# One-hot keys of the odd gate maps: a subtraction and a product on GpSimd and a Relu on ScalarE in place of comparisons, and a transposed read of the maps

## The chip, the core and the metric

The kernel runs on one core of one Trainium2 chip. The metric is the time of one execution on the device, in microseconds (us).

## The reference

Two transformer blocks in float32, one after the other, over 256 tokens of width 1024. Each ends in a PEER layer: every token scores 8 heads x 2 halves x 128 keys, keeps the 16 best (key 1, key 2) pairs of each head, so 128 of 16384 experts, and sums these experts' outputs by gate. The part that matters here:

```python
e = i1 * N_KEYS + i2
gate = jax.nn.softmax(best, axis=-1)
u = u_exp[e]
v = v_exp[e]
act = jax.nn.gelu(jnp.einsum("thkd,td->thk", u, xb))
return jnp.einsum("thk,thkd->td", (gate * act).astype(xb.dtype), v)
```

## The kernel before

It is written by hand for each engine, with its own instruction order and semaphores. Weights stream from memory on SyncE's queue into a ring `raw`; ScalarE rounds each half to `hi`, VectorE makes `lo = raw - hi`, and TensorE multiplies three products of halves (`hi*hi`, `hi*lo`, `lo*hi`).

The experts aren't gathered. A stage `u` computes the activation of all 16384 experts for all 256 tokens into `dense`, laid out as [key 2 on the partitions, key 1 `i`, token `t`], with `t` innermost (256 values), while VectorE picks the best keys. A stage `v` then multiplies all of `dense` with all output rows. Between the two stands the gate map stage, once in each block, which multiplies `dense` by a map that holds each chosen expert's gate and zero elsewhere:

- `chosenT` holds for each token (column) its 128 chosen key-1 numbers, key-2 numbers and gates on the partitions.
- For each token a one-hot matrix `onehot` [choice, key 1] and a one-hot matrix `gatehot` [choice, key 2] scaled by the gate are made, each 128x128. Their product on TensorE (L660) sums over the choices and is the token's map.
- A map buffer `j` (there are MAPS = 4, each a PSUM bank) takes 4 tokens; 16 rounds `g` of 4 buffers cover the 256 tokens, so 64 maps, 32 even and 32 odd, in each stage.
- VectorE makes all of `gatehot` before scaling (L1318) and `onehot` of the even buffers (L1314), each as one comparison of 128x512, and applies the maps to `dense` (`apply`, L1326). Its order is apply(0), one-hots of 0, apply(1), one-hot of 1, and so on, one round ahead.
- GpSimd makes `onehot` of the odd buffers, one comparison of 128x128 for each token (L401).
- ScalarE multiplies each token's `gatehot` by its gate (L936), four of 128x128 for a buffer.

An odd `onehot` buffer is free again when TensorE has made its map (`wmap`), a PSUM map when it has been applied (`w_done`). Stage `v` starts when all 64 maps are applied. `chosenT` and the one-hots lie in SBUF.

Of the kernel before, what the change touches and what calls it, by code (L numbers as in the profile page):

```python
# [26 lines left out]
ALU = mybir.AluOpType  # L27
ACT = mybir.ActivationFunctionType
AX = mybir.AxisListType

P = 128
# [15 lines left out]
MAPS = 4  # L47
# [87 lines left out]
def two_blocks_kernel(nc, xT_in, memT_in, cols_in, front1, front2, u1, v1, u2, v2, biasA_in, gatew_in, keys_in,  # L135
                      ada_in, c_in, out):
    with ExitStack() as ctx:
# [3 lines left out]
        def sem(name):  # L141
            return ctx.enter_context(nc.semaphore(name))
# [12 lines left out]
        ones = sb("ones", [P, P])  # L155
        blockones = sb("blockones", [P, P])
        iota = sb("iota", [P, P])
# [19 lines left out]
        def cut(at, *dims):  # L177
# [10 lines left out]
        dense = big[:, :].rearrange("p (i t) -> p i t", t=T)  # L188
# [49 lines left out]
        chosenT = chosen[:, :, :, :].rearrange("p a b c -> p a (b c)")  # L238
        flat = scores[:, :, :, :].rearrange("p a b c -> p (a b c)")
        onehot = flat[:, 0:2048].rearrange("p (b t n) -> p b t n", b=MAPS, t=4)  # L240
# [6 lines left out]
        maps = [ps[:, b, :] for b in (6, 7, 0, 1)]  # L247
# [47 lines left out]
        top_done, gate_sub, gate_exp, gate_done = (sem(n) for n in (  # L295
            "topk_done", "topgate_sub", "topgate_exp", "topgate_done"))
        ch_tr, ch_t = sem("chosen_transposed"), sem("chosen_copied")
        hot_even, hot_odd = sem("one_hots_i1_even"), sem("one_hots_i1_odd")
        hot2, hot_gate = sem("one_hots_i2"), sem("one_hots_gated")
        wmap, w_done = sem("gate_map"), sem("gate_map_applied")  # L300
# [5 lines left out]
        def is_static(v):  # L306
            return isinstance(v, int)
# [70 lines left out]
        @block.gpsimd  # L378
        def _(pool):
            n = [0]  # L380

            def link(ins):
                n[0] += 1
                ins.then_inc(pool_chain, 1)
                pool.wait_ge(pool_chain, n[0])

            def select(view, pattern, base, mult, fill, op=ALU.is_ge):
                return pool.affine_select(out=view, in_=view, compare_op=op, fill=fill, base=base, pattern=pattern,
                                          channel_multiplier=mult)

            def one_hots(b):

                pool.wait_ge(ch_t, b)

                for g in range(64 // MAPS):
                    for j in range(1, MAPS, 2):
                        if g:
                            pool.wait_ge(wmap, 64 * (b - 1) + MAPS * (g - 1) + j + 1)
                        for t in range(4):
                            tok = 4 * MAPS * g + 4 * j + t  # L400
                            ins = pool.tensor_scalar(onehot[:, j, t, :], iota[:, :], chosenT[:, 0, tok:tok + 1], None,  # L401
                                                     ALU.is_equal)
                        ins.then_inc(hot_odd, 1)

            link(pool.memset(ones[:, :], 1.0))
            link(pool.memset(zeros[:, :], 0.0))
            link(pool.memset(eps[:, :], EPS))
            link(pool.memset(ident[:, :], 0.0))
            link(select(ident[:, :], [[-1, P]], 0, 1, 1.0, ALU.not_equal))

            link(pool.memset(blockones[:, :], 0.0))
            for b in range(2):
                link(pool.memset(blockones[64 * b:64 * b + 64, 64 * b:64 * b + 64], 1.0))
            link(pool.iota(iota[:, :], pattern=[[1, P]], base=0, channel_multiplier=0,
                           allow_small_or_imprecise_dtypes=True))
            link(pool.memset(upad[:, :, :], 0.0))
            pool.engine_nop().then_inc(consts, 1)

            pool.wait_ge(bias_in_s, 16)

            link(pool.tensor_scalar(biasA, biasA, 8.0, None, ALU.mult))
            for qt in range(QT):
                for half in range(2):
                    limit = CHUNK * (2 * qt + half + 1)
                    v = biasA[64 * half:64 * half + 64, :, qt, :]
                    link(select(v, [[0, 8], [-1, T]], limit - 1, 0, NEG))
            pool.engine_nop().then_inc(att_ready, 1)

            for h in range(4):
                pool.wait_ge(m_e, h + 1)  # L430
                select(mls_w[:, h % 2, :, :], [[-P, QT], [1, T]], 0, -1, 0.0).then_inc(m_mask, 1)
            one_hots(1)

            pool.wait_ge(w_done, 64)
            pool.dma_start(memT, memT_in).then_inc(mem_in_s, 16)
            pool.wait_ge(x_ready, 2)
            pool.dma_start(gw2, gatew_in[1]).then_inc(gw_in_s[1], 16)
            link(pool.iota(dist[:, :, :], pattern=[[P, QT], [-1, T]], base=0, channel_multiplier=1,
                           allow_small_or_imprecise_dtypes=True))
            pool.engine_nop().then_inc(swa_d, 1)  # L440
            pool.wait_ge(swa_d, 2)
            link(select(biasS, [[0, 8], [P, QT], [-1, T]], 0, 1, NEG))
            link(select(biasS, [[0, 8], [-P, QT], [1, T]], P - 1, -1, NEG))
            pool.wait_ge(fox_d, 1)
            link(select(biasF, [[0, 8], [P, QT], [-1, T]], 0, 1, NEG))
            pool.engine_nop().then_inc(att_ready, 1)

            pool.wait_ge(att["y"], len(ITEMS))
            pool.dma_start(keysB, keys_in[1]).then_inc(keys_in_s[1], 16)
            one_hots(2)  # L450


# [351 lines left out]
        def _(act):  # L804
# [113 lines left out]
            def experts(b):  # L918

                for c in range(8):  # L920
                    act.wait_ge(sc_ps, 8 * (b - 1) + c + 1)
                    act.activation(scores[:, c // 4, 4 * (c % 4):4 * (c % 4) + 4, :].rearrange("p a n -> p (a n)"),
                                   bw[c % 2], ACT.Copy).then_inc(sc_taken, 1)
                act.preload_act_table(ACT.Gelu_apprx_tanh if b == 1 else ACT.Gelu)
                run(f"u{b}", to(dense, ACT.Gelu_apprx_tanh if b == 1 else ACT.Gelu))
                act.wait_ge(gate_sub, b)
                g = chosen[:, 2, :, :].rearrange("p a b -> p (a b)")
                act.activation(g, g, ACT.Exp).then_inc(gate_exp, 1)
                act.wait_ge(ch_t, b)

                def gate_hots(g):
                    for j in range(MAPS):
                        act.wait_ge(hot2, g * MAPS + (64 * (b - 1) + j + 1))
                        for t in range(4):
                            tok = g * 4 * MAPS + (4 * j + t)
                            ins = act.activation(gatehot[:, j, t, :], gatehot[:, j, t, :], ACT.Copy,  # L936
                                                 scale=chosenT[:, 2, bass.ds(tok, 1)])
                        ins.then_inc(hot_gate, 1)

                gate_hots(0)  # L940
                with act.Fori(1, 64 // MAPS) as g:
                    gate_hots(g)
                r = RUNS[f"v{b}"]
                act.wait_ge(w_done, 64 * b)

                def body(g):
                    for j in range(GROUP):
                        u = g * GROUP + j
                        base = EXP_BLOCKS * (b - 1)

                        if is_static(g) and g == 0 and j < 2:
                            act.wait_ge(used, r.half0)
                        else:
                            act.wait_ge(used, u * 2 + (r.half0 - 2))
                        act.activation(act_hi[:, j % 2, :], dense[:, bass.ds(u, 1), :].rearrange("p a t -> p (a t)"),  # L955
                                       ACT.Copy).then_inc(ahi, 1)
                        for h in range(2):
                            weight_hi(r, g, j, h)

                groups(act, r, body)  # L960
# [38 lines left out]
            for c in range(2):  # L999
                ins = act.activation(tmp[:, 2 * c:2 * c + 2, :].rearrange("p a t -> p (a t)"), bx[c], ACT.Ln,  # L1000
                                     bias=eps[:, :], scale=1.0 / P)
# [30 lines left out]
                bias=cols[:, bass.ds(COLS["b_gate"][0] + u, 1)]))  # L1032
# [16 lines left out]
            for k, batch in enumerate(batches):  # L1049

                for i in batch:
                    src, mat, d, g, n = head_norm(i)
# [7 lines left out]
                for i in batch:  # L1060
                    n = head_norm(i)[4]
# [13 lines left out]
        def _(dve):  # L1075
# [196 lines left out]
            def experts(b):  # L1272
# [48 lines left out]
                def apply(g, j):  # L1321

                    n = g * MAPS + (64 * (b - 1) + j)
                    dve.wait_ge(wmap, n + 1)
                    d = dense[:, :, bass.ds(g * 4 * MAPS + 4 * j, 4)]
                    dve.tensor_tensor(d, maps[j].rearrange("p (t i) -> p i t", t=4), d, ALU.mult)\  # L1326
                        .then_inc(w_done, 1)

                for j in range(MAPS):
# [311 lines left out]
```

## Time and profile before

| | us |
|---|---|
| median of 3 runs (lowest to highest) | 2599.23 (2598.55 to 2607.07) |
| the profiled execution, its own time | 2607.07 |
| its span in the profile | 2605.0 |
| first gate map stage, 805.2 to 913.1 | 107.9 |
| second gate map stage, 2118.5 to 2225.8 | 107.3 |

PE is TensorE (PEld its weight loads), DVE VectorE, ACT ScalarE, POOL GpSimd. L401 is line 401 of the kernel. A group's row names line, engine, operation, written and read buffers, partitions x elements and count; then busy us and the mean ns of one; then the engine's idle time just before them and what ended it. A timeline row has start and length in us, and x2 means two instructions merged. `big` holds `dense`, `scores` the one-hots. In the table by stretch the pairs of numbers are busy us and instruction count, then follow TensorE's granted clock as a share of full speed, the DMA share and GB/s.

### The profile page before, as it was taken

Reading aid. Unit: us, or ns where it says so; the run is one execution under the profiler, and the core shown is the slowest. Engines: PE = TensorE matmul, PEld = TensorE weight load, DVE = VectorE, ACT = ScalarE, POOL = GpSimd, SP = SyncE. Lnnn points to the kernel's source line nnn. Section 1 sums busy time; section 2 is a strip of 40 time slices with the busy share of each in tenths; the row PEclk is TensorE's granted clock in tenths of the full one; section 3 lists DMA queues with packets and bytes.
Section 4 is the critical chain, followed back from the end, with each engine's and each line's share of the span. In section 5 each row is a group of like instructions: output and inputs, shape, how many; then the busy total and the mean of one; then the engine's idle time right before and its main releaser. Section 6 shows DMA issues by size and latency. Waiting matters only on the chain.

```text
span 2605.0 us, 53888 instructions
## 1 busy us (share of the span) xinstructions
PE 2330.1 (89%) x18096; PEld 2239.9 (86%) x18096; DVE 1741.7 (67%) x3632; ACT 1291.1 (50%) x2842; POOL 253.5 (10%) x286
## 2 busy tenths in 40 slices
PE   3887789999997699999889988799999976999998
PEld 3785579999996599999879946799999975999998
DVE  6665554888877955565633456638888869655555
ACT  3345244545556745455534554345555457545554
POOL 3000000000006900000010000000000049100000
PEclk7998789999998999999989979899999999999999
DMA  8761134555551055555434402345555520455554
GB/s 313 258 234 54 45 130 148 178 180 187 181 185 49 0 186 181 182 185 179 137 106 161 169 1 81 123 144 184 180 178 184 185 81 0 139 184 182 180 185 145
DMA packets 106072, 389.62 MB, mean 150 GB/s; under 512 B 12032, under 2 KB 12160, under 8 KB 105232
## 3 DMA queue, kind: packets, MB, share of 16 engines
q1 hardware_dynamic: 104688, 381.73, 42.8%
q10 hardware_dynamic: 992, 4.88, 0.5%
q0 software_dynamic: 320, 2.13, 0.2%
q8 instruction: 36, 0.59, 0.1%
q14 instruction: 36, 0.29, 0.0%
HBM read 387.64 MB, written 1.05 MB: 149 GB/s over the span
## 4 chain that ended last, share of the span: by engine, by line
PE 81%; POOL 8%; DVE 6%; ACT 3%; DMA 1%; issue 1%; SPq 0%; ACTq 0%; POOLq 0%; DVEq 0%
PE ps L533 19%; PE ps L502 16%; PE ps L497 16%; PE ps L499 15%; PE ps L537 9%; POOL scores L401 8%; DVE big L1113 1%; DMA big<-ada_in 1%; PE ps L612 1%; PE ps L592 1%; DVE act_lo L1166 1%; DVE lo L1090 1%; PE ps L602 1%; PE ps L640 1%; PE ps L491 1%
## 5 line engine op out<-in xcount | busy, mean ns | idle before, releaser
L827 ACT ACTIVATE hi<-raw 128x512 fp32r<-128x512 f32 x1356 | 776.2, 620 | 88.9 <-PE ps L502 87.1
L1090 DVE TENSOR_TENSOR lo<-raw,hi 128x512 fp32r<-128x512 f32 x844 | 551.7, 695 | 193.7 <-ACT hi L827 192.7
L497 PE MATMUL ps<-act_hi,hi 128*128 128x256 f32 x3376 | 557.6, 288 | 83.6 <-DVE act_lo L1166 41.8
L502 PE MATMUL ps<-act_hi,lo 128*128 128x256 f32 x3376 | 554.7, 287 | 26.1 <-DVE lo L1090 26.1
L497 PEld LDWEIGHTS ps<-act_hi,hi 128*128 128x128 f32 x3376 | 478.3, 197 | 90.2 <-DVE act_lo L1166 68.4
L499 PE MATMUL ps<-act_lo,hi 128*128 128x256 f32 x3376 | 553.4, 287 | 0.0
L533 PE MATMUL ps<-act_hi,hi 128*128 128x256 f32 x2048 | 513.9, 283 | 0.0
L533 PE MATMUL ps<-act_lo,hi 128*128 128x256 f32 x2048 | 513.5, 283 | 0.0
L502 PEld LDWEIGHTS ps<-act_hi,lo 128*128 128x128 f32 x3376 | 476.4, 196 | 28.9 <-DVE lo L1090 28.8
L499 PEld LDWEIGHTS ps<-act_lo,hi 128*128 128x128 f32 x3376 | 476.9, 196 | 0.0
L852 ACT ACTIVATE big<-ps 128x256 f32 (+1 forms) x354 | 135.8, 383 | 592.1 <-PE ps L502 592.1
L1358 DVE TENSOR_TENSOR lo<-raw,hi 128x512 fp32r<-128x512 f32 x512 | 329.8, 688 | 133.0 <-ACT hi L827 125.5
L533 PEld LDWEIGHTS ps<-act_lo,hi 128*128 128x128 f32 x2048 | 393.2, 192 | 0.1
L533 PEld LDWEIGHTS ps<-act_hi,hi 128*128 128x128 f32 x2048 | 393.2, 192 | 0.1
L537 PE MATMUL ps<-act_hi,lo 128*128 128x256 f32 x2048 | 329.2, 283 | 0.0
L401 POOL TENSOR_SCALAR scores<-iota,chosen 128x128 f32<-128x128 f32 x256 | 212.3, 848 | 1038.4 <-DVEq L1305 1038.4
L1344 DVE TENSOR_TENSOR act_lo<-big,act_hi 128x256 fp32r<-128x256 f32 x256 | 108.8, 425 | 300.4 <-ACT act_hi L955 300.4
L955 ACT ACTIVATE act_hi<-big 128x256 fp32r (+1 forms) x256 | 106.8, 417 | 368.1 <-PE ps L537 361.1
L537 PEld LDWEIGHTS ps<-act_hi,lo 128*128 128x128 f32 x2048 | 282.6, 192 | 0.0
L660 PE MATMUL ps<-scores 128*128 128x128 f32 x1024 | 137.2, 290 | 80.4 <-DVE big L1326 68.1
L660 PEld LDWEIGHTS ps<-scores 128*128 128x128 f32 x1024 | 125.4, 200 | 92.7 <-DVE big L1326 63.8
L936 ACT ACTIVATE scores<-scores,chosen 128x128 f32<-128x128 f32 x512 | 162.7, 390 | 55.1 <-DVE scores L1318 50.3
(176 smaller groups left out, 1361.5 us busy)
## 6 DMA issues: line engine op xcount, KB each, us to landing
raw<-u SPq DMA_DIRECT2D x256, 512.0 KB, 3.3
raw<-v SPq DMA_DIRECT2D x256, 512.0 KB, 3.4
raw<-front SPq DMA_DIRECT2D x166, 512.0 KB, 3.2
big<-ada_in SPq DMA_DIRECT2D x48, 512.0 KB, 5.5
big<-biasA_in ACTq DMA_DIRECT2D x1, 2048.0 KB, 10.2
xT<-xT_in ACTq DMA_DIRECT2D x1, 1024.0 KB, 9.4
big<-keys_in ACTq DMA_DIRECT2D x1, 1024.0 KB, 13.6
scores<-memT_in POOLq DMA_DIRECT2D x1, 1024.0 KB, 6.7
```

The costliest lines, as they stand in the source:

```text
L401: ins = pool.tensor_scalar(onehot[:, j, t, :], iota[:, :], chosenT[:, 0, tok:tok + 1], None, ALU.is_equal)
L497: pe.matmul(out_ap, hi_l(k), hi_r(k), start=(first and k == 0), stop=False, skip_group_check=True)
L499: pe.matmul(out_ap, hi_l(k), lo_r(k), start=False, stop=False, skip_group_check=True)
L502: mm = pe.matmul(out_ap, lo_l(k), hi_r(k), start=False, stop=(last and k == n - 1), skip_group_check=True)
L533: pe.matmul(acc[:, k0 + k, :], w[:, s, k, :], a[:, b, :], start=False, stop=False, skip_group_check=True)
L537: mm = pe.matmul(acc[:, k0 + k, :], lo[:, s, k, :], act_hi[:, b, :], start=False, stop=False, skip_group_check=True)
L660: mm = pe.matmul(maps[j][:, t * P:t * P + P], onehot[:, j, t, :], gatehot[:, j, t, :], start=True, stop=True)
L827: act.activation(hi[:, s, :, :], raw[:, rs, 4 * h:4 * h + 4, :], ACT.Copy).then_inc(hi_done, 1)
L852: return lambda u, p: act.activation(dst[:, bass.ds(u, 1), :].rearrange("p a t -> p (a t)"), p, func)
L936: ins = act.activation(gatehot[:, j, t, :], gatehot[:, j, t, :], ACT.Copy, scale=chosenT[:, 2, bass.ds(tok, 1)])
L1090: dve.tensor_tensor(lo[:, s, :, :], raw[:, rs, 4 * h:4 * h + 4, :], hi[:, s, :, :].bitcast(F32), ALU.subtract).then_inc(lo_done, 1)
L1358: dve.tensor_tensor(lo[:, s, :, :], raw[:, rs, 4 * h:4 * h + 4, :], hi[:, s, :, :].bitcast(F32), ALU.subtract).then_inc(lo_done, 1)
```

## The change

GpSimd makes an odd `onehot` buffer in two instructions of 128x512: `d = iota - key`, then `d * d` in place, which waits for the first by the new semaphore `hot_d`. ScalarE turns it into the one-hot by `Relu(1 - d*d)` in place, ahead of the gate multiplications of that buffer, behind the new semaphore `hot_sq`; `hot_odd`, for which TensorE waits, now comes from ScalarE. GpSimd's rounds become a loop with waits on register values. `apply` walks `dense` and the map with the tokens outside and key 1 inside, instead of key 1 outside and the 4 tokens inside.

```diff
--- before.py
+++ after.py
@@ -295,6 +295,7 @@
         top_done, gate_sub, gate_exp, gate_done = (sem(n) for n in (
             "topk_done", "topgate_sub", "topgate_exp", "topgate_done"))
         ch_tr, ch_t = sem("chosen_transposed"), sem("chosen_copied")
+        hot_d, hot_sq = sem("one_hot_distances"), sem("one_hot_squares")
         hot_even, hot_odd = sem("one_hots_i1_even"), sem("one_hots_i1_odd")
         hot2, hot_gate = sem("one_hots_i2"), sem("one_hots_gated")
         wmap, w_done = sem("gate_map"), sem("gate_map_applied")
@@ -392,15 +393,22 @@
 
                 pool.wait_ge(ch_t, b)
 
-                for g in range(64 // MAPS):
+                def body(g):
                     for j in range(1, MAPS, 2):
-                        if g:
-                            pool.wait_ge(wmap, 64 * (b - 1) + MAPS * (g - 1) + j + 1)
-                        for t in range(4):
-                            tok = 4 * MAPS * g + 4 * j + t
-                            ins = pool.tensor_scalar(onehot[:, j, t, :], iota[:, :], chosenT[:, 0, tok:tok + 1], None,
-                                                     ALU.is_equal)
-                        ins.then_inc(hot_odd, 1)
+                        n = g * (MAPS // 2) + (32 * (b - 1) + j // 2)
+                        if not is_static(g):
+                            pool.wait_ge(wmap, g * MAPS + (64 * (b - 1) + j - MAPS + 1))
+                        key = chosenT[:, 0, bass.ds(g * 4 * MAPS + 4 * j, 4)]
+                        pool.tensor_tensor(onehot[:, j, :, :], iota[:, :].unsqueeze(1).broadcast_to([P, 4, P]),
+                                           key.unsqueeze(2).broadcast_to([P, 4, P]), ALU.subtract)\
+                            .then_inc(hot_d, 1)
+                        pool.wait_ge(hot_d, n + 1)
+                        pool.tensor_tensor(onehot[:, j, :, :], onehot[:, j, :, :], onehot[:, j, :, :], ALU.mult)\
+                            .then_inc(hot_sq, 1)
+
+                body(0)
+                with pool.Fori(1, 64 // MAPS) as g:
+                    body(g)
 
             link(pool.memset(ones[:, :], 1.0))
             link(pool.memset(zeros[:, :], 0.0))
@@ -930,6 +938,11 @@
 
                 def gate_hots(g):
                     for j in range(MAPS):
+                        if j % 2:
+
+                            act.wait_ge(hot_sq, g * (MAPS // 2) + (32 * (b - 1) + j // 2 + 1))
+                            act.activation(onehot[:, j, :, :], onehot[:, j, :, :], ACT.Relu, bias=ones[:, 0:1],
+                                           scale=-1.0).then_inc(hot_odd, 1)
                         act.wait_ge(hot2, g * MAPS + (64 * (b - 1) + j + 1))
                         for t in range(4):
                             tok = g * 4 * MAPS + (4 * j + t)
@@ -1322,8 +1335,8 @@
 
                     n = g * MAPS + (64 * (b - 1) + j)
                     dve.wait_ge(wmap, n + 1)
-                    d = dense[:, :, bass.ds(g * 4 * MAPS + 4 * j, 4)]
-                    dve.tensor_tensor(d, maps[j].rearrange("p (t i) -> p i t", t=4), d, ALU.mult)\
+                    d = dense[:, :, bass.ds(g * 4 * MAPS + 4 * j, 4)].rearrange("p i t -> p t i")
+                    dve.tensor_tensor(d, maps[j].rearrange("p (t i) -> p t i", t=4), d, ALU.mult)\
                         .then_inc(w_done, 1)
 
                 for j in range(MAPS):
```

## Rows read from the trace of the kernel before

**Rows 1.** The page: busy shares, and the chain that ended last by line.

```profile
PE 2330.1 (89%) x18096; PEld 2239.9 (86%) x18096; DVE 1741.7 (67%) x3632; ACT 1291.1 (50%) x2842; POOL 253.5 (10%) x286
...
PE ps L533 19%; PE ps L502 16%; PE ps L497 16%; PE ps L499 15%; PE ps L537 9%; POOL scores L401 8%; DVE big L1113 1%; DMA big<-ada_in 1%; PE ps L612 1%; PE ps L592 1%; DVE act_lo L1166 1%; DVE lo L1090 1%; PE ps L602 1%; PE ps L640 1%; PE ps L491 1%
```

**Rows 2.** By stretch: start, end, length; then PE, PEld, DVE, ACT, POOL busy us.

```profile
805.20:913.10 107.90, 69.65 (x513) 64.06 (x514) 101.14 (x160) 81.25 (x256) 106.45 (x128) 0.94 0.00 0
...
2118.50:2225.80 107.30, 67.63 (x513) 61.73 (x514) 101.20 (x159) 81.43 (x256) 105.88 (x128) 0.97 0.00 0
```

**Rows 3.** Groups of instructions from 805.2 to 913.1 us, by shape.

```profile
L936 ACT ACTIVATE scores<-scores,chosen 128x128 f32<-128x128 f32 x256 | 81.3, 390 | 27.9 <-DVE scores L1318 25.9
...
L1318 DVE TENSOR_TENSOR scores<-iota,chosen 128x512 f32<-128x512 f32 x64 | 46.0, 722 | 0.0
L1326 DVE TENSOR_TENSOR big<-ps,big 128x512 f32 x60 | 41.2, 686 | 4.6 <-PE ps L660 2.4
```

**Rows 4.** Timeline of one pair of maps: start, length, engine, line.

```profile
849.88 0.68 DVE L1326 TENSOR_TENSOR big<-ps,big 128x512 f32 x1
850.10 1.28 ACT L936 ACTIVATE scores<-scores,chosen 128x128 f32<-128x128 f32 x4
850.49 0.68 DVE L1314 TENSOR_TENSOR scores<-iota,chosen 128x512 f32<-128x512 f32 x1
...
850.66 2.05 PE L660 MATMUL ps<-scores 128*128 128x128 f32 x16 [1.23 <-DVE big L1326]
851.09 0.78 DVE L1318 TENSOR_TENSOR scores<-iota,chosen 128x512 f32<-128x512 f32 x1
851.96 0.69 DVE L1326 TENSOR_TENSOR big<-ps,big 128x512 f32 x1
852.01 2.65 ACT L936 ACTIVATE scores<-scores,chosen 128x128 f32<-128x128 f32 x8 [0.63 <-DVE scores L1318]
...
853.16 0.69 DVE L1326 TENSOR_TENSOR big<-ps,big 128x512 f32 x1
```

**Rows 5.** Timeline of the same pair, GpSimd's instructions one by one.

```profile
850.41 1.14 POOL L401 TENSOR_SCALAR scores<-iota,chosen 128x128 f32<-128x128 f32 x1
...
851.53 0.79 POOL L401 TENSOR_SCALAR scores<-iota,chosen 128x128 f32<-128x128 f32 x1
...
852.31 0.60 POOL L401 TENSOR_SCALAR scores<-iota,chosen 128x128 f32<-128x128 f32 x1
...
852.89 0.83 POOL L401 TENSOR_SCALAR scores<-iota,chosen 128x128 f32<-128x128 f32 x1
```

**Rows 6.** Timeline at 48 to 66 us and at 112 us, VectorE and GpSimd.

```profile
48.69 10.77 POOL L421 TENSOR_SCALAR big<-big 128x4096 f32<-128x4096 f32 x1 [43.49 <-DMA big<-biasA_in]
...
50.74 7.54 DVE L1090 TENSOR_TENSOR lo<-raw,hi 128x512 fp32r<-128x512 f32 x1 [1.70 <-ACT hi L827]
...
59.61 10.86 POOL L388 TENSOR_SCALAR_AFFINE_SELECT big<-big 64x2048 f32<-64x2048 f32 x4
...
59.95 2.95 DVE L1113 CUSTOM_DVE_ANT_0 big<-big 128x1024 f32<-128x1024 f32 x1
...
62.83 2.95 DVE L1113 CUSTOM_DVE_ANT_0 big<-big 128x1024 f32<-128x1024 f32 x1
...
112.59 1.22 DVE L1113 CUSTOM_DVE_ANT_0 big<-big 128x1024 f32<-128x1024 f32 x1
```

**Rows 7.** GpSimd's select of 128x512, group over the whole span.

```profile
L388 POOL TENSOR_SCALAR_AFFINE_SELECT big<-big 128x512 f32<-128x512 f32 x4 | 2.5, 620 | 218.1 <-ACT big L994 218.1
```

**Rows 8.** ScalarE's table loads of one line, group over the whole span.

```profile
L928 ACT ACT_TABLE_LOAD x2 | 2.6, 1283 | 0.0
```

**Rows 9.** ScalarE's activations with a bias column, timeline at 1521 us.

```profile
1520.94 2.40 ACT L1056 ACTIVATE big<-ps,eps 128x512 f32<-128x512 f32 x4
```

**Rows 10.** VectorE's small copies by shape, groups over the whole span.

```profile
L1293 DVE COPY gsum<-chosen 128x16 f32<-128x16 f32 x2 | 0.3, 168 | 0.0
...
L1503 DVE COPY g_col<-ps 128x16 f32<-128x16 f32 x1 | 0.2, 173 | 0.5 <-PE ps L584 0.5
```

## The prediction

> **What bounds the kernel now.** I read first the page's shares and the chain by line [rows 1]. TensorE is busy 89% of the span, but the chain that ended last holds 8% of GpSimd time, all of it on L401, the line that the change rewrites. The table by stretch [rows 2], cut at L401's first and last instructions, isolates the two gate-map stages: 805.2 to 913.1 us and 2118.5 to 2225.8 us, 107.9 and 107.3 us, 215.2 us together. DMA moves nothing there, and the expert stage behind each starts only when the last map has been applied, so a microsecond of a stage is a microsecond of the kernel.
>
> Inside the stage two engines are full: GpSimd 106.4 of 107.9 us, VectorE 101.1. ScalarE has 81.3, TensorE 69.6. One pair of maps (an even and an odd one, 8 tokens) recurs 32 times per stage. In its rows [rows 4] VectorE's five instructions start at 849.88, 850.49, 851.09, 851.96 and (behind a step of 0.60) 852.56; 853.16 is the next pair's first: a period of 3.28 us. Four steps are 0.60 to 0.61 us; one is 0.87, behind the L1318 that took 0.78 instead of 0.68 us. So VectorE works 3.0 us and loses 0.27. ScalarE's eight gate multiplications take 2.65 us, then it waits 0.61 to 0.63 us. GpSimd's comparisons start 1.12, 0.78 and 0.58 us apart (850.41, 851.53, 852.31, 852.89) [rows 5]; the fourth step makes up the 3.28.
>
> Those uneven steps of equal instructions are the key: they follow VectorE's instructions with two SBUF inputs (L1314, L1318; L1326 reads PSUM and SBUF). The 850.41 comparison starts just before the L1314 at 850.49 and is late by 0.54 us, about that instruction's length; then the L1318 behind it is the long one. Elsewhere the same is plain [rows 6]. GpSimd's 10.77 us multiplication of the bias begins at 48.69; a VectorE subtraction of two SBUF tensors that starts at 50.74 takes 7.54 us, where the same shape takes 0.68 [rows 4]. Then selects and VectorE's ADA products alternate: a product takes 2.95 instead of 1.22 us, the starts are 2.88 apart, which is 1.15 us for one product plus 1.73 for one select. They take turns; they don't share. 1.73 us for 2048 elements is 0.845 ns per element read.
>
> **The change part by part.** (1) Removed: four GpSimd comparisons of 128x128 per odd map. The undisturbed one steps 0.58 us, so 2.3 us of own work per pair, and 3.28 with its waits for VectorE [rows 5].
>
> (2) Added on GpSimd: a subtraction and an in-place product, each 128x512 from two SBUF inputs, the second behind the first's semaphore. No two-input GpSimd row exists. Below: a select of 128x512 takes 0.62 us, holding its read for 0.43 by 0.845 ns per element [rows 6, 7]. A reading of both operands in turn at that pace gives 2 x 0.43 = 0.87. Above: the bias multiplication, 10.77 us for 4096 elements, is 2.63 ns per element, or 1.35 us for 512; the subtraction that it held ended at 58.28, so it went on at 57.60, 8.91 us after the multiplication's start: a hold of 2.18 ns per element, 1.11 us for 512 [rows 6]. Arithmetic with a two-operand read should lie near that row, not near the select: I take 1.1 us held and 1.25 us from start to start. For the semaphore to itself I allow 0.1 us. Its own work is then 2.6 us per pair, above the 2.3 before, and its hold 2.2 us; before, the one hold visible is the 0.27 us that VectorE lost per pair plus parts that met nothing.
>
> GPSIMD Engine Reference, section Elementwise — side-by-side cycle accounting, of the Trainium skill gives 4497 ns for a two-input addition of 2048 elements; an estimate from it is 1.12 us for 512 plus a fixed part; with 1.15 in place of my 1.25 the sum would stay within 3 us of mine. No run here shows it yet.
>
> (3) What the hold does on VectorE. Per pair VectorE has three two-input one-hots (1.8 us) that must take turns with 2.2 us of GpSimd: 4.0 us at least. If every hold falls fully in front of a one-hot, 3.0 + 2.2 = 5.2. VectorE's order is apply, one-hot, one-hot, apply, one-hot. When GpSimd gets its turn after a one-hot, two times of three an apply follows, which covers 0.6 of the 1.1 (0.5 lost); one time of three another one-hot follows (1.1 lost): 0.7 on average, 1.4 for two holds, 4.4 us. GpSimd waits for its buffer at times and may miss the bad slot (1.0 lost, 4.0). I take 4.3 us per pair: 1.03 more than 3.28 (rounded), x 32 = 33 us per stage, 66 for both.
>
> (4) ScalarE gets one Relu of 128x512 with a bias column per odd map. Four 128x512 activations with a bias column take 2.40 us together, 0.60 each, and one alone shows about 0.7 [rows 9]. ScalarE then works 2.65 + 0.6 = 3.25 us per pair: its idle 0.63 is filled, nothing is over. In a 4.3 us pair that is covered by VectorE; without that cover it leaves 3.25 as a floor, so this edit alone forbids a gain. Copy and Relu need no new table if both are in the loaded one. Were there a load at each switch, two per pair, of 1.28 us each [rows 8], would add 2.6 x 64 = 166 us. But ScalarE goes from L928's Exp to L936's Copy, and of L936's 27.9 us of idle time in a stage 25.9 are VectorE's [rows 3], which leaves no room for loads there; Relu is as plain a function, and I give that no chance of its own.
>
> (5) The apply is transposed: PSUM is read in sequence instead of 512 bytes apart, and dense, read and written before in runs of four tokens, now steps 1 KB from element to element. The PSUM part has nothing to give: L1326's mean of 686 ns [rows 3] is that of a one-hot, 0.68, which reads no PSUM [rows 4]. For SBUF, the one strided row is L1293, 16 values 64 bytes apart in 168 ns, against 173 for a contiguous copy of 16 values [rows 10]. I take zero; above, twice the time per element makes its step 1.2 us instead of 0.60. Since an apply overlaps a GpSimd hold, that adds less than 2 x 0.6: VectorE works 1.8 + 2.4 = 4.2 with the holds mostly beneath it, 4.3 to 4.7.
>
> (6) The GpSimd loop replaces unrolled code, waits take register values; VectorE's and ScalarE's loops over the maps are of that kind now, and their steps of 0.60 and 2.65 us for eight [rows 4] have no gap for it. Nothing. Behind the stage, the memT load on GpSimd's queue starts later, but its consumer is a whole expert stage away.
>
> Sum: the profiled execution took 2607.07 us (span 2605.0), 7.8 above the median of 2599.23. 2607 + 66 = 2673 for it, 2599 + 66 = 2665 against the median.
>
> **The rivals.** (A) The new GpSimd instructions are cheap, near the select: hold 0.43 each. Then 1.8 + 0.87 is below VectorE's 3.0, and ScalarE's 3.25 rules: -0.03 x 64 = -2, 2597 to 2605. For it: GpSimd does run 128x512 in 0.62. Against: only the select does; both arithmetic rows (0.58 us for 128 elements, 2.63 ns per element) are over twice as slow.
>
> (B) The latency ring. An odd one-hot buffer is reused every four maps, two pairs, 6.55 us. Its ring was four comparisons and TensorE, 3.28 + 1.02 and its semaphores, about 4.5 us. Now: subtraction 1.25, 0.1, product 1.25, 0.1, Relu 0.7, four gate multiplications 1.28 (they stand behind the Relu in ScalarE's order), TensorE 1.02 (half of the 2.05 of a pair), the other semaphores 0.2: 5.9 us, plus up to 1.3 when ScalarE is in another map's four: 7.2, or 3.6 per pair [rows 4]. If turns cost little this decides: +0.32 x 64 = 20 us at most, 2602 to 2620; a hold of 0.87 gives about as much (1.8 + 1.74 = 3.54).
>
> (C) Faster. The chain names GpSimd as what ends last. If an instruction takes under about 0.9 us, GpSimd falls off the chain, VectorE's 0.27 us gap closes to 3.0 us per pair, and ScalarE keeps up only if its multiplications pack at the 0.30 us step of a group of four [rows 4] throughout (8 x 0.30 + 0.6 = 3.0): -0.27 x 64 = -17 us, 2582. It needs both; the first has one row for it, the second none over eight.
>
> (D) The stride bites. Four tokens were contiguous, 16 bytes; now each element is its own line. With (3) as forecast the pair is up to 4.7 us: +91, 2690, more if an element costs over twice its time. SBUF — State Buffer, section Door 1: The DMA port swizzle, of the Trainium skill states that each access that crosses to a new 16-byte line pays a penalty; by that rule the forecast would be (D), while the 168 ns row here shows none over 16 elements.
>
> **How the numbers follow.** Forecast 0.62 (2635 to 2690), B 0.12, D 0.11 (2690 to 2730), A 0.10, C 0.03, an effect I haven't seen 0.02. The bounds 4.0 and 5.2 per pair give +46 and +123. The range 2608 to 2722 leaves out A, C, the low end of B and the top of D. A measurement of this kernel tells about 0.3% (7.8 us) from no change. Faster is C, 0.03; same is A and a little of B (below 2607), 0.12; slower the rest, 0.85.
>
> **What would show it.** Both stages at 125 to 150 us, nothing else changed. GpSimd subtraction and product 1.1 to 1.5 us each and longer where they meet a one-hot; L1314 and L1318 means well above 0.72, up to 1.8 us; the apply at 0.69 us as before (1.1 or more says D). ScalarE with more idle time, not less, and Relu near 0.7 us. If GpSimd's instructions are 0.6 us, A or C; if VectorE's one-hots keep 0.72 while the pair grows, B. I am wrong if the engines don't take turns for these instructions, or if their reads are short within a long instruction.

## The result and the profile after

The changed kernel takes 2697.69 us (median of 4 runs, 2695.14 to 2701.42) against 2602.84 (4 runs, 2598.55 to 2607.07): a ratio of 1.0368, 95% interval 1.0349 to 1.0386, or 95 us more. The forecast was 2665 in 2608 to 2722.

The page of the profile after has GpSimd's row of the 40 slices, TensorE's granted clock in the same slices, and the chain by line (the last line):

```profile
POOL 3000000000005500000010000000000054100000
PEclk7998799999997699999989989899999967899999
...
PE ps L541 18%; PE ps L510 15%; PE ps L505 15%; PE ps L507 15%; PE ps L545 9%; DVE big L1339 4%; DVE scores L1331 3%; DVE scores L1327 1%; DVE big L1126 1%; PE ps L620 1%; PE ps L600 1%; DMA big<-ada_in 1%; DVE act_lo L1179 1%; DVE lo L1103 1%; PE ps L648 1%
```

L401, 8% of the chain before [rows 1], is gone; L1339 (the apply), L1331 and L1327 (VectorE's one-hots) came in with 4, 3 and 1%. GpSimd is half idle in its two stages. The two stages, from VectorE's first one-hot to the end of its last apply (columns as in [rows 2]):

```profile
800.90:956.10 155.20, 107.72 (x518) 95.58 (x519) 155.16 (x161) 99.97 (x288) 78.37 (x64) 0.69 0.00 0
2159.70:2315.30 155.60, 107.12 (x520) 94.97 (x521) 155.57 (x160) 99.63 (x288) 77.41 (x64) 0.70 0.00 0
```

They take 155.2 and 155.6 us, where [rows 2] had 107.9 and 107.3, cut a little shorter, at the start of the last apply. Both profiles have the same two marks for an equal cut, the copies of `chosenT` ahead of a stage and the first `act_hi` behind it: 804.00 to 913.82 and 2117.30 to 2226.57 before, 799.83 to 956.13 and 2158.53 to 2315.30 after. That is 219.1 against 313.1 us, 94.0 more. The spans of these two executions are 2605.0 and 2693.1 us, 88.1 apart, so all that lies outside the two stages is 5.9 us shorter, less than the 8.5 us by which executions of the kernel before differ among themselves: the loss lies in the two stages. One pair of maps takes 155.2 / 32 = 4.85 us; the first stage before, from the first one-hot at 805.13 to the end of the last apply at 913.79, gives 3.40 by the same count (the 3.28 of the prediction is the step in the middle of the stage).

The groups of the first stage after, by shape, answer to [rows 3]. Two rows of the kernel before that are not among those stand first, then those after:

```profile
L401 POOL TENSOR_SCALAR scores<-iota,chosen 128x128 f32<-128x128 f32 x128 | 106.4, 850 | 514.2 <-DVEq L1305 514.2
...
L1314 DVE TENSOR_TENSOR scores<-iota,chosen 128x512 f32<-128x512 f32 x32 | 22.1, 692 | 0.0
```

```profile
L949 ACT ACTIVATE scores<-scores,chosen 128x128 f32<-128x128 f32 x256 | 81.7, 390 | 55.7 <-DVE scores L1331 55.4
L1339 DVE TENSOR_TENSOR big<-ps,big 128x512 f32 x60 | 77.3, 1288 | 0.0
L1331 DVE TENSOR_TENSOR scores<-iota,chosen 128x512 f32<-128x512 f32 x64 | 54.2, 850 | 0.0
L406 POOL TENSOR_TENSOR scores<-scores 128x512 f32<-128x512 f32 x32 | 40.2, 1255 | 2.5
L402 POOL TENSOR_TENSOR scores<-iota,chosen 128x512 f32<-128x512 f32 x32 | 38.2, 1195 | 579.8 <-DVEq L1318 513.8 <-PE ps L668 66.0
L1327 DVE TENSOR_TENSOR scores<-iota,chosen 128x512 f32<-128x512 f32 x32 | 31.3, 977 | 0.0
L944 ACT ACTIVATE scores<-scores,ones 128x512 f32<-128x512 f32 x32 | 22.6, 707 | 0.0
```

VectorE is busy for all of the stage and its groups show no idle time. Its two applies of a pair went from 686 to 1288 ns each; the one-hots from 722 to 850 (L1318, now L1331) and from 692 to 977 (L1314, now L1327). GpSimd's subtraction and product take 1195 and 1255 ns. ScalarE has its Relu (707 ns) and yet waits 55.7 us, twice as long as before. One pair in the timeline, answering to [rows 4, 5]:

```profile
882.69 1.27 DVE L1339 TENSOR_TENSOR big<-ps,big 128x512 f32 x1
...
883.51 1.04 POOL L402 TENSOR_TENSOR scores<-iota,chosen 128x512 f32<-128x512 f32 x1 [1.89 <-PE ps L668]
883.88 1.21 DVE L1331 TENSOR_TENSOR scores<-iota,chosen 128x512 f32<-128x512 f32 x1
...
884.62 1.37 POOL L406 TENSOR_TENSOR scores<-scores 128x512 f32<-128x512 f32 x1
885.01 1.28 DVE L1339 TENSOR_TENSOR big<-ps,big 128x512 f32 x1
...
886.22 0.67 DVE L1327 TENSOR_TENSOR scores<-iota,chosen 128x512 f32<-128x512 f32 x1
...
886.83 0.67 DVE L1331 TENSOR_TENSOR scores<-iota,chosen 128x512 f32<-128x512 f32 x1
```

The apply at 882.69 is followed at 883.88, a step of 1.19 instead of 0.60. The one-hot at 883.88 takes 1.21 instead of 0.68: the subtraction on GpSimd has begun at 883.51 and takes 1.04 us, its undisturbed length. The product then starts at 884.62 and takes 1.37. The one-hots at 886.22 and 886.83 meet nothing and take 0.67. So there are two losses: a longer apply, in every apply, and turns between the engines, in some one-hots. By the groups they account for the pair: VectorE's undisturbed 3.0 us, 2 x 0.60 for the two applies, and 2 x 0.850 + 0.977 - 3 x 0.68 = 0.64 for the three one-hots are 4.84 us, against 4.85.

### The profile page after: what moved, and what is told of

Same layout as the page of the kernel before. It is cut to its first block, busy times and chain, and to the rows that moved or that the text cites. A ratio compares the mean times of both kernels' runs of the same rounds, so it can differ in the third digit from the quotient of the medians.

```text
span 2693.1 us, 54111 instructions
## 1 busy us (share of the span) xinstructions
PE 2399.2 (89%) x18096; PEld 2298.4 (85%) x18096; DVE 1850.1 (69%) x3632; ACT 1327.6 (49%) x2906; POOL 196.7 (7%) x158
## 4 chain that ended last, share of the span: by engine, by line
PE 78%; DVE 14%; issue 3%; ACT 3%; DMA 1%; DVEq 1%; SPq 0%; ACTq 0%
PE ps L541 18%; PE ps L510 15%; PE ps L505 15%; PE ps L507 15%; PE ps L545 9%; DVE big L1339 4%; DVE scores L1331 3%; DVE scores L1327 1%; DVE big L1126 1%; PE ps L620 1%; PE ps L600 1%; DMA big<-ada_in 1%; DVE act_lo L1179 1%; DVE lo L1103 1%; PE ps L648 1%
## 5 line engine op out<-in xcount | busy, mean ns | idle before, releaser
L668 PE MATMUL ps<-scores 128*128 128x128 f32 x1024 | 212.1, 379 | 98.3 <-ACT scores L949 92.2
L668 PEld LDWEIGHTS ps<-scores 128*128 128x128 f32 x1024 | 187.7, 275 | 123.0 <-DVE big L1339 97.1
L1339 DVE TENSOR_TENSOR big<-ps,big 128x512 f32 (+1 forms) x128 | 164.3, 1287 | 0.0
```

The costliest lines, as they stand in the source:

```text
L668: mm = pe.matmul(maps[j][:, t * P:t * P + P], onehot[:, j, t, :], gatehot[:, j, t, :], start=True, stop=True)
L1339: dve.tensor_tensor(d, maps[j].rearrange("p (t i) -> p t i", t=4), d, ALU.mult)\
```

## The experiments

Every ratio is against runs of the kernel before that were made together with the runs of the experiment.

**The apply alone.** The kernel before with this:

```diff
-                    d = dense[:, :, bass.ds(g * 4 * MAPS + 4 * j, 4)]
-                    dve.tensor_tensor(d, maps[j].rearrange("p (t i) -> p i t", t=4), d, ALU.mult)\
+                    d = dense[:, :, bass.ds(g * 4 * MAPS + 4 * j, 4)].rearrange("p i t -> p t i")
+                    dve.tensor_tensor(d, maps[j].rearrange("p (t i) -> p t i", t=4), d, ALU.mult)\
```

> The kernel before with only the transposed apply. Theory, stride: the apply shows about 1.29 us as in the changed kernel, VectorE works 1.8 + 2 x 1.2 = 4.2 us per pair, with the 0.27 us that it loses to GpSimd up to 4.5: 59 to 78 us slower than before. Rival, as predicted: the apply is 0.69 us when GpSimd does the old comparisons, no change, and the 1.29 us is a product of the longer GpSimd instructions.

2663.87 against 2603.02 us, ratio 1.0238 (1.0221 to 1.0255): 61 us. VectorE's groups in its first stage:

```profile
L1326 DVE TENSOR_TENSOR big<-ps,big 128x512 f32 x60 | 77.3, 1288 | 1.1 <-PE ps L660 1.1
L1318 DVE TENSOR_TENSOR scores<-iota,chosen 128x512 f32<-128x512 f32 x64 | 44.3, 695 | 0.0
L1314 DVE TENSOR_TENSOR scores<-iota,chosen 128x512 f32<-128x512 f32 x32 | 23.2, 727 | 0.0
```

The apply takes 1288 ns with the old comparisons on GpSimd too. It is the access that costs, whatever GpSimd does, and the step of the prediction that priced it at nothing is refuted. The whole is 61 us and not 0.60 x 128 = 77, because the pair took 3.28 us before while VectorE itself had 3.0 of work: the first 0.28 us of the 1.2 that the two applies add fill that gap.

**The keys alone.** The changed kernel with the apply of before (the edit above, undone), so the subtraction, the product and the Relu remain.

> The changed kernel with the apply of before, so only the subtraction, product and Relu. Theory, turns: 3.0 us of VectorE plus 1.0 to 1.4 us that it waits for GpSimd's two holds, 4.0 to 4.4 per pair: 46 to 72 us slower than before. Rival, stride alone: the apply was nearly the whole loss, this one is at most 15 us slower.

2658.38 against 2603.02 us, ratio 1.0217 (1.0200 to 1.0234): 55 us. VectorE's groups in its first stage, and behind them four rows of its timeline:

```profile
L1331 DVE TENSOR_TENSOR scores<-iota,chosen 128x512 f32<-128x512 f32 x64 | 69.2, 1084 | 0.0
L1339 DVE TENSOR_TENSOR big<-ps,big 128x512 f32 x60 | 40.7, 678 | 0.0
L1327 DVE TENSOR_TENSOR scores<-iota,chosen 128x512 f32<-128x512 f32 x32 | 32.5, 1017 | 0.0
```

```profile
857.58 1.04 POOL L402 TENSOR_TENSOR scores<-iota,chosen 128x512 f32<-128x512 f32 x1 [2.77 <-PE ps L668]
...
857.68 1.49 DVE L1327 TENSOR_TENSOR scores<-iota,chosen 128x512 f32<-128x512 f32 x1
...
858.70 1.37 POOL L406 TENSOR_TENSOR scores<-scores 128x512 f32<-128x512 f32 x1
859.09 1.52 DVE L1331 TENSOR_TENSOR scores<-iota,chosen 128x512 f32<-128x512 f32 x1
```

The apply is back at 678 ns, and the one-hots have 1084 and 1017. The turns can be followed: the subtraction has its turn from 857.58, and the one-hot that starts at 857.68 needs 1.49 instead of 0.68 us; the product, starting at 858.70, is stretched from 1.04 to 1.37 by that one-hot, and holds up the next one (859.09), which takes 1.52. The hold can be worked out: the first one-hot ended at 859.17, so its 0.68 us began at 858.49, 0.91 us after the subtraction's start. The product's work began 0.33 us late, at 859.03, and the second one-hot's at 859.93, 0.90 us later. The apply, which reads PSUM and one SBUF operand, keeps its 678 ns throughout. By the groups, the one-hots of a pair last 2 x 1.084 + 1.017 = 3.19 us, 1.15 more than three undisturbed ones of 0.68; with VectorE's 3.0 us that makes 4.15 per pair, 0.87 above 3.28, and 0.87 x 64 is the 55 us.

**No second SBUF operand on VectorE.** The kernel before; VectorE copies iota once per stage into a free PSUM bank and compares from there.

```diff
+                link(dve.tensor_copy(bx[3][:, 0:P], iota[:, :]))
...
-                        dve.tensor_tensor(onehot[:, j, :, :], iota[:, :].unsqueeze(1).broadcast_to([P, 4, P]),
+                        dve.tensor_tensor(onehot[:, j, :, :], bx[3][:, 0:P].unsqueeze(1).broadcast_to([P, 4, P]),
...
-                    dve.tensor_tensor(gatehot[:, j, :, :], iota[:, :].unsqueeze(1).broadcast_to([P, 4, P]),
+                    dve.tensor_tensor(gatehot[:, j, :, :], bx[3][:, 0:P].unsqueeze(1).broadcast_to([P, 4, P]),
```

> The kernel before, with VectorE's one-hots taking iota from a PSUM copy, so that none of its instructions has two SBUF inputs. Theory, turns: GpSimd's comparisons all step 0.58 us, VectorE's 0.27 us gap closes, 3.0 to 3.05 us per pair, 14 to 18 us faster than before. Rival: the gap has another cause (the ring of waits), no change within 4 us.

2584.86 against 2603.02 us, ratio 0.9933 (0.9917 to 0.9950): 18 us faster. The groups of its first stage:

```profile
L401 POOL TENSOR_SCALAR scores<-iota,chosen 128x128 f32<-128x128 f32 x128 | 74.6, 600 | 533.5 <-DVEq L1306 514.3 <-PE ps L660 19.2
...
L1319 DVE TENSOR_TENSOR scores<-ps,chosen 128x512 f32<-128x512 f32 x64 | 43.4, 681 | 0.0
L1327 DVE TENSOR_TENSOR big<-ps,big 128x512 f32 x60 | 40.9, 681 | 1.3 <-PE ps L660 1.3
L1315 DVE TENSOR_TENSOR scores<-ps,chosen 128x512 f32<-128x512 f32 x32 | 21.8, 681 | 0.0
```

The comparisons on GpSimd take 600 ns on average instead of 850, and GpSimd, 99% busy before, now waits 19.2 us for TensorE; VectorE's three groups are equal at 681. Nothing but the place of one operand was changed, and reading it from PSUM is no faster in itself: 681 ns, where an undisturbed one-hot from SBUF takes 0.68 us.

**The keys with iota in PSUM.** The keys alone, plus the edit above.

> The subtraction, product and Relu with the apply of before, and iota for VectorE in PSUM. Theory, turns: nothing of VectorE waits for GpSimd, one-hots at 0.69 us; ScalarE's 3.25 us or the ring's 3.6 us per pair remain: -2 to +20 us against before. Rival: the added GpSimd and ScalarE work costs by latency alone, and this is as slow as the same kernel with iota in SBUF.

2584.03 against 2603.02 us, ratio 0.9927 (0.9910 to 0.9943): 19 us faster than before, where the same kernel with iota in SBUF is 55 us slower. The expectation, -2 to +20 us, missed: the floors of 3.25 and 3.6 us per pair that it rests on aren't there. The stretch of its first stage, groups of it, and three rows of ScalarE's timeline:

```profile
801.70:900.40 98.70, 75.84 (x517) 64.57 (x518) 95.96 (x160) 95.02 (x288) 66.58 (x64) 0.96 0.00 0
```

```profile
L949 ACT ACTIVATE scores<-scores,chosen 128x128 f32<-128x128 f32 x256 | 78.4, 389 | 5.7 <-DVE scores L1332 5.7
...
L1332 DVE TENSOR_TENSOR scores<-ps,chosen 128x512 f32<-128x512 f32 x64 | 43.4, 681 | 0.0
L1340 DVE TENSOR_TENSOR big<-ps,big 128x512 f32 x60 | 40.9, 681 | 1.3 <-PE ps L668 1.3
L402 POOL TENSOR_TENSOR scores<-iota,chosen 128x512 f32<-128x512 f32 x32 | 33.3, 1042 | 539.4 <-DVEq L1319 514.2 <-PE ps L668 25.2
L406 POOL TENSOR_TENSOR scores<-scores 128x512 f32<-128x512 f32 x32 | 33.3, 1042 | 2.5
L944 ACT ACTIVATE scores<-scores,ones 128x512 f32<-128x512 f32 x32 | 22.7, 709 | 0.4 <-POOL scores L406 0.4
```

```profile
852.62 2.43 ACT L949 ACTIVATE scores<-scores,chosen 128x128 f32<-128x128 f32 x8
854.95 0.71 ACT L944 ACTIVATE scores<-scores,ones 128x512 f32<-128x512 f32 x1
855.56 2.43 ACT L949 ACTIVATE scores<-scores,chosen 128x128 f32<-128x128 f32 x8
```

The stage takes 98.7 us, 3.08 per pair. GpSimd's two instructions cost 1042 ns undisturbed. ScalarE is busy 95.0 of 98.7 us and VectorE 96.0. With iota in PSUM the old comparisons gave 2584.86 us and the new keys give 2584.03: neither the ring of latencies nor ScalarE's added Relu costs anything. So the 74 us between the two kernels with the new keys is all turns; 18 to 19 of them are those that the kernel before lost already.

**The changed kernel with iota in PSUM.** The same edit on the changed kernel; only the strided apply remains as a loss.

> The changed kernel with iota for VectorE's one-hots in PSUM, so nothing takes turns; the strided apply stays. Theory: VectorE's 1.8 + 2 x 1.2 = 4.2 us per pair alone set it, 59 us slower than before, and the turns are then worth 95 - 59 = 36 us of the change. Rival, the strided apply itself is held by GpSimd: it stays near 95 us slower.

2658.18 against 2603.08 us, ratio 1.0215 (1.0197 to 1.0233): 55 us slower. VectorE in its first stage:

```profile
L1340 DVE TENSOR_TENSOR big<-ps,big 128x512 f32 x60 | 77.4, 1290 | 1.3 <-PE ps L668 1.3
L1332 DVE TENSOR_TENSOR scores<-ps,chosen 128x512 f32<-128x512 f32 x64 | 43.2, 677 | 0.0
```

The apply is at 1290 ns although no one-hot takes turns any more, and the gain of 40 us (95 - 55) is what the turns cost in the changed kernel; 0.64 us of one-hots per pair x 64 is 41.

**Which side of the apply.** Two kernels with one strided side each; `spare` is a part of `act_lo` or `act_hi` that nobody uses in this stage (its definition is left out of the edit below). In the first the product goes to a spare tile, so `dense` stays unscaled; in the second the spare tile is read in place of `dense`, which gets wrong values:

```diff
-                    d = dense[:, :, bass.ds(g * 4 * MAPS + 4 * j, 4)]
-                    dve.tensor_tensor(d, maps[j].rearrange("p (t i) -> p i t", t=4), d, ALU.mult)\
+                    d = dense[:, :, bass.ds(g * 4 * MAPS + 4 * j, 4)].rearrange("p i t -> p t i")
...
+                    dve.tensor_tensor(spare, maps[j].rearrange("p (t i) -> p t i", t=4), d, ALU.mult)\
```

In the second the last line is:

```diff
+                    dve.tensor_tensor(d, maps[j].rearrange("p (t i) -> p t i", t=4), spare, ALU.mult)\
```

> The kernel before; the apply reads dense 1 KB apart as in the change but writes its product to a spare contiguous tile, so dense stays unscaled. Theory, the read is what costs: the apply still shows about 1.29 us. Rival, the write: 0.69 us.

> The kernel before; the apply reads a spare contiguous tile in place of dense and writes its product to dense 1 KB apart, so dense gets wrong values. Theory, the read is what costs: 0.69 us. Rival, the write: about 1.29 us. If both sides cost alone, both runs show 1.29.

One execution each, 2625.05 and 2619.78 us against 2603.08. An apply and the start behind it, reading 1 KB apart; then the group that writes 1 KB apart (820 to 890 us), and an apply of it with the start behind it:

```profile
851.46 1.03 DVE L1327 TENSOR_TENSOR act_hi<-ps,big 128x512 fp32r<-128x512 f32 x1
852.40 0.70 DVE L1318 TENSOR_TENSOR scores<-iota,chosen 128x512 f32<-128x512 f32 x1
```

```profile
L1327 DVE TENSOR_TENSOR big<-ps,act_lo 128x512 f32 x41 | 42.2, 1028 | 0.0
```

```profile
853.05 1.01 DVE L1327 TENSOR_TENSOR big<-ps,act_lo 128x512 f32 x1
853.91 0.67 DVE L1318 TENSOR_TENSOR scores<-iota,chosen 128x512 f32<-128x512 f32 x1
```

Neither theory nor rival came true, in either run. Reading alone takes 1.03 us, a step of 0.94; writing alone 1028 ns, with steps of 0.86 to 0.90. By the steps, reading costs about 0.35 us over 0.60 and writing about 0.28, and the two together 0.60. The order in which PSUM is read changed too, but the one-hots with iota in PSUM read it in sequence in 681 ns, so it isn't the cause.

**Runs of two tokens.** The kernel before; the apply walks two tokens innermost (8 bytes), then key 1, then the other two.

```diff
-                    d = dense[:, :, bass.ds(g * 4 * MAPS + 4 * j, 4)]
-                    dve.tensor_tensor(d, maps[j].rearrange("p (t i) -> p i t", t=4), d, ALU.mult)\
+                    d = dense[:, :, bass.ds(g * 4 * MAPS + 4 * j, 4)].rearrange("p i (a t) -> p a i t", a=2)
+                    dve.tensor_tensor(d, maps[j].rearrange("p (a t i) -> p a i t", a=2, t=2), d, ALU.mult)\
```

> The kernel before with the apply in runs of two tokens (8 bytes) instead of four (16 bytes) or one (the change). If every new run of 16 bytes costs one more element time, 256 runs give about 0.69 + 0.3 = 0.9 to 1.0 us; if two elements of a run are enough to hide it, 0.69 us and no change to the kernel. Only above 0.75 us can the kernel be slower, by up to 0.6 x 32 x 2 = 38 us.

2600.82 (10 runs) against 2603.08 us, ratio 0.9996 (0.9985 to 1.0007): no change, though VectorE's spare 0.28 us per pair would hide a small loss from the kernel's time. The group (820 to 890 us) shows the apply itself:

```profile
L1326 DVE TENSOR_TENSOR big<-ps,big 128x512 f32 x44 | 31.3, 711 | 0.0
```

711 ns against 686: two elements of a run hide nearly all, although the runs doubled in number. The cost isn't one per run; it comes when a run has a single element.

**The same 512 elements 16 bytes apart.** The apply multiplies other elements of `dense`, every one once, at a distance of 16 bytes instead of 1 KB.

```diff
-                    d = dense[:, :, bass.ds(g * 4 * MAPS + 4 * j, 4)]
-                    dve.tensor_tensor(d, maps[j].rearrange("p (t i) -> p i t", t=4), d, ALU.mult)\
+                    d = dense[:, bass.ds(g * 8, 8), :].rearrange("p i (b f) -> p (i b) f", f=4)[:, :, j:j + 1]
+                    d = d.rearrange("p (t i) f -> p t (i f)", t=4)
+                    dve.tensor_tensor(d, maps[j].rearrange("p (t i) -> p t i", t=4), d, ALU.mult)\
```

> The kernel before with an apply that reads and writes 512 elements of dense 16 bytes apart (other elements than the reference's, every element of dense once), PSUM in sequence. Theory, the cost is the new run of 16 bytes at each element, at any distance: about 1.29 us as with 1 KB. Rival, the 1 KB distance is what costs: 0.69 us.

One execution, 2630.17 us against 2601.38; two applies and the one-hots behind them:

```profile
850.81 1.06 DVE L1327 TENSOR_TENSOR big<-ps,big 128x512 f32 x1
851.78 0.67 DVE L1318 TENSOR_TENSOR scores<-iota,chosen 128x512 f32<-128x512 f32 x1
852.38 1.11 DVE L1327 TENSOR_TENSOR big<-ps,big 128x512 f32 x1
853.39 0.67 DVE L1314 TENSOR_TENSOR scores<-iota,chosen 128x512 f32<-128x512 f32 x1
```

The steps are 0.97 and 1.01 us (1.06 and 1.11 us long). The expectation had 1.29 or 0.69, and neither came. So 0.4 of the 0.6 us is there at 16 bytes already, and the distance adds 0.2. Why it does, these runs don't tell.

## Why the prediction was right, and where it was not

The direction and the place held. The range held too, but in part by luck: the forecast's own band, 2635 to 2690, was missed, and 2697.69 lies within the stated range only because that took in the lower part of rival (D). Of the signs named, 155 us is above the 125 to 150 for a stage, and the apply at 1.29 us is the sign named for (D). Point by point:

- *The stages are what moves, a microsecond of a stage is one of the kernel.* Shown: 94.0 us more in the stages, 95 in the medians.
- *The engines take turns.* Shown, in both directions: with iota in PSUM the one-hots and GpSimd's instructions all fall to their undisturbed lengths, 74 us apart for one operand's place. SBUF — State Buffer, section Who interferes with whom, of the Trainium skill states that a VectorE instruction with two SBUF inputs contends with a GpSimd instruction that reads SBUF, and one with at most one SBUF input, outside the 2-port modes, doesn't; the runs agree (one-hots 1084 and 681 ns, the apply 678 and 681).
- *GpSimd's price, 1.25 us a step and 1.1 held.* Somewhat high: 1.04 us undisturbed. The row of the bias multiplication was the right neighbour, the select (0.62) the wrong one. GPSIMD Engine Reference, section Elementwise — side-by-side cycle accounting, of the Trainium skill, from whose figure the estimate was 1.12 us, was nearer.
- *4.3 us per pair from the turns, +66.* The keys alone make +55, 0.87 instead of 1.03 us per pair. The mechanism is right, the hold was mis-sized: 1.1 us in the sum, 0.90 by the rows of the keys alone.
- *The transposed apply at nothing.* This step failed. It costs 0.60 us per apply, +61 alone and 95 - 55 = 40 on top of the keys. The forecast ended only 33 us low because its turns, 11 us too high for the keys alone, made up for a part of it, and because the turns shrink under a longer apply; what happened is rival (D), whose upper bound, a step of 1.2 us, is the measured one, and to which I gave 0.11. Its forecast of +91 is 4 off.
- *One overlaps the other.* Right, in (D): 61 + 55 = 116 alone, 95 together. An apply doesn't take turns with GpSimd, so a longer one can cover more of its hold, and the one-hots' means fall from 1084 and 1017 to 850 and 977.
- *ScalarE's floor of 3.25 us forbids a gain.* Wrong in size. With iota in PSUM a pair steps 2.94 us (852.62 to 855.56), Relu included, because ScalarE's eight multiplications pack at 0.30 us with hardly a wait (5.7 us in the stage), the condition in (C) for which I saw no row. (C) and (A) still fell, by GpSimd's price. Rival (B), the ring, is refuted as a floor of 3.6: the same ring ran at 2.94 us per pair.

Why the step failed: it rested on L1293 [rows 10], 168 against 173 ns. At the 0.35 us for 512 elements that one strided side costs, 16 elements would show 11 ns, and 173 and 168 came from different lines, of which one reads PSUM. The row could not tell zero from the doubling. The rule of the 16-byte line in SBUF — State Buffer, section Door 1: The DMA port swizzle, of the Trainium skill, which I weighed and set aside, pointed the right way, and the runs agree in part: 1288 ns at one element per line, 711 at two. At 16 bytes there is also one element per line, in about 1.08 us, so a part of the size depends on the distance. Taken as rival (D) was summed, the forecast would have been +91.

## What to carry to other kernels

A VectorE instruction with two SBUF operands and a GpSimd instruction that reads SBUF take turns, and the profile books the wait as length, not as idle time: compare the means of one shape within and outside the overlap. Moving one small, reused operand to PSUM took the turns away and gave 18 us here. When an access pattern of VectorE on float32 is turned, keep two neighbouring elements innermost on the SBUF side, which was nearly free here, and don't clear a price on a row too short to show it.

## What the runs showed of the hardware beyond that

TensorE's granted clock in the two stages fell from a mean of 0.94 and 0.97 [rows 2] to 0.69 and 0.70, between its two levels of 1.2 and 2.4 GHz, for the same matmuls in a longer stage (TensorE was busy for 107.7 us of the first stage instead of 69.7). It cost nothing, as VectorE's groups show no idle time. With the stage at 98.7 us it was 0.96. The length of the stage alone doesn't explain it: with the elements 16 bytes apart the first stage took 123.3 us, and the clock stayed at 0.97. There TensorE waited for GpSimd's comparisons; what makes the difference stays open.
